# Input x loaded as channels by tokens, sums of squares by a product with ones, first two key products paced by channel blocks

**Profiler page.** How to read it: one execution, slowest core, us unless ns; L and a number is a source line. 1 busy time by engine, 2 the same in 40 slices (tenths; PEclk the granted TensorE clock), 3 DMA queues, 4 the chain that set the end, 5 groups by cost and what they waited for, 6 DMA issues and landing times.

```text
span 532.9 us, 19648 instructions; the slowest of 8 cores (519.7 to 532.9 us)
## 1 busy us (share of the span) xinstructions
PE 462.2 (87%) x8817; PEld 352.5 (66%) x8817; DVE 233.2 (44%) x555; ACT 165.8 (31%) x388; POOL 134.2 (25%) x201
## 2 busy tenths in 40 slices
PE   2699988779889999879889887997799999998896
PEld 1598987538777777657568565675576667766541
DVE  3943769525455666523483832231333123321230
ACT  5723482753325343222332311001101034323220
POOL 1340020434551752484370540020010000000000
PEclk9999989988989999879889988999958999999999
DMA  8951221614101623230400458464865889999820
GB/s 259 333 169 42 83 76 45 213 61 158 45 2 50 193 82 86 77 92 4 160 2 3 161 163 276 161 215 153 288 222 189 346 315 319 335 322 312 305 98 21
DMA packets 24046, 85.74 MB, mean 161 GB/s; under 512 B 2691, under 2 KB 3867, under 8 KB 23835
## 3 DMA queue, kind: packets, MB, share of 16 engines
q1 hardware_dynamic: 23963, 84.49, 48.0%
HBM read 83.94 MB, written 0.27 MB: 158 GB/s over the span
## 4 chain that ended last, share of the span: by engine, by line
PE 74%; DVE 9%; issue 9%; ACT 4%; POOL 2%; DMA 2%; DVEq 0%; POOLq 0%; ACTq 0%
PE g_bank L860 19%; PE g_bank L856 9%; PE g_bank L919 5%; PE g_bank L867 4%; PE g_bank L930 3%; PE d_bank L1022 3%; PE d_bank L992 3%; PE d_bank L827 3%; PE d_bank L841 2%; PE d_bank L1035 2%; PE d_bank L1040 2%; DVE dnc L1691 2%; PE g_bank L925 2%; PE d_bank L1060 2%; PE d_bank L1106 1%
## 5 line engine op out<-in xcount | busy, mean ns | idle before, releaser
L2158 POOL TENSOR_TENSOR nm<-nn,cst 128x256 f32<-128x256 f32 x72 | 49.9, 694 | 62.7 <-PE d_bank L994 40.6
L1924 DVE TENSOR_TENSOR yx<-yx,d_bank 128x512 f32<-128x512 f32 x48 | 31.2, 683 | 43.3 <-PE d_bank L1035 41.9
L1691 DVE SCALAR_TENSOR_TENSOR dnc<-g_bank,par,dnc 128x270 f32<-128x270 f32 x64 | 28.9, 494 | 24.7 <-ACT dnc L1406 23.9
L1578 ACT COPY wx<-d_bank 128x256 f32<-128x256 f32 x48 | 15.5, 375 | 70.9 <-PE d_bank L994 70.6
L860 PE MATMUL g_bank<-raw,hown_tok 128*32 128x256 f32 x464 | 34.1, 401 | 3.1 <-issue 3.1
L2023 DVE SCALAR_TENSOR_TENSOR u_c<-d_bank,par,u_c 128x64 f32<-128x64 f32 x44 | 9.5, 278 | 52.8 <-ACT u_c L1602 52.6
L1628 DVE TENSOR_TENSOR w_lo<-raw,w_hi 128x1024 fp32r<-128x1024 f32 x18 | 23.0, 1286 | 18.2 <-ACT w_hi L1360 18.2
L919 PE MATMUL g_bank<-hT_hi,w_hi 128*128 128x274 f32 x128 | 28.2, 303 | 3.2 <-DVE dnc L1691 1.8
L992 PEld LDWEIGHTS d_bank<-yx,nm 64*64 64x64 f32 x480 | 18.1, 145 | 17.9 <-issue 15.9
L992 PE MATMUL d_bank<-yx,nm 64*64 64x64 f32 x480 | 22.4, 236 | 8.1 <-issue 7.2
L919 PE MATMUL g_bank<-hT_lo,w_hi 128*128 128x274 f32 x128 | 27.6, 298 | 0.0
(11 more groups left out here) (411 smaller groups left out, 1119.7 us busy)
## 6 DMA issues: line engine op xcount, KB each, us to landing
raw<-in_stream SPq DMA_DIRECT2D x76, 512.0 KB, 5.3
raw_more<-in_stream SPq DMA_DIRECT2D x35, 512.0 KB, 7.2
raw_late<-in_stream SPq DMA_DIRECT2D x21, 512.0 KB, 7.8
raw_chain<-in_stream SPq DMA_DIRECT2D x12, 512.0 KB, 7.4
xt<-in_xs SPq DMA_DIRECT2D x5, 512.0 KB, 8.0
cst<-in_consts SPq DMA_DIRECT2D x1, 1777.0 KB, 20.3
mx<-in_mem SPq DMA_DIRECT2D x1, 1024.0 KB, 10.0
bias<-bias_rows SPq DMA_DIRECT2D x1, 664.1 KB
```

Of the source, the lines that this page charges most:

```text
L1691: ins = v.scalar_tensor_tensor(y, g_filled(fg + b)[:, j:j + n], param("conv", j * 12 + (c + 4) % 12), y, ALU.mult, ALU.add)
L1924: free(v.tensor_tensor(y, y, filled(f)[:, :], ALU.subtract), f)
L2158: say(g_.tensor_tensor(nm[:, b, l % 2], nn[:, b], four(pair_mask(l)), ALU.mult), nm_made)
```

**Timings so far.**

| what | value |
|---|---|
| median of 3 runs | 535.87 us |
| profiled execution, its own time | 534.86 us |
| its span, slowest core | 532.9 us |
| spans of the 8 cores | 519.7 to 532.9 us |
| TensorE matmul busy | 462.2 us, 87% |
| VectorE busy | 233.2 us, 44% |
| ScalarE busy | 165.8 us, 31% |
| GpSimd busy | 134.2 us, 25% |
| granted TensorE clock, slowest core | 0.941 |
| TensorE busy in 20 to 25 us | 2.70 of 5 us |
| TensorE busy in 50 to 70 us | 20.00 of 20 us |
| TensorE busy in 70 to 90 us | 16.13 of 20 us |

**Task.**

```python
def rmsnorm(x, g):
    y = x * lax.rsqrt(jnp.mean(x * x, axis=-1, keepdims=True) + EPS)
    return y * g

h = rmsnorm(x, norm_mix_g)                       # x (1, 512, 1024)
aq, ak, av, dq, dk, dv, dz, db, da, mq, gates = _split(h @ w_in, IN_SPLITS)
...
qkv = silu(dwconv_centred(concat([dq, dk, dv]), dn_conv_w))   # 5 taps
beta = sigmoid(db)
g = -exp(a_log) * softplus(da + dt_bias)
...                                              # three mixers, merge, gated MLP
```

**Modification.** x comes from the host as 8 blocks of 128 channels by 548 tokens. The squares of a block are made on ScalarE (even blocks) or VectorE (odd blocks), and products with a matrix of ones add them up over the channels, the sum standing in every partition. VectorE forms the mean, ScalarE the root, VectorE the reciprocal, all as 128 by 548. VectorE then scales block by block, ScalarE rounds the high part and VectorE subtracts the low part. The products dn 0 and dn 1 are cut into 8 pieces by channel block; a piece of dn 0 waits for its block alone, and dn 1 follows four blocks behind. The step "ba_w" now stands behind dn 1; before, it stood between dn 0 and dn 1. The splits of the first three weights move too.

```diff
-    order = [("xn", 0), ("xn", 1), ("x", 0), ("xn", 2), ("x", 1), ("xn", 3), ("x", 2), ("xn", 4), ("x", 3), ("x", 4), ("hown",), ("hkey",)]
+    order = [("xsq", k) for k in range(KT)] + [("ss",), ("rs",), ("h", 0)]
+    first, second = pieces("dn", 0), pieces("dn", 1)
+    for k in range(KT):
+        order += ([("h", k + 1)] if k + 1 < KT else []) + [("split", k), first[k]] + (second[k - LAG:k - LAG + 1] if k >= LAG else [])
+    order += second[KT - LAG:] + [("hown",), ("hkey",)]
-    beside = {0: [("ba_w",)], 1: pieces("bap") + [("bias_a",)], 2: [("baT",)], ...
-    for c in range(8):
-        order += pieces("dn", c) + beside.get(c, [])
+    beside = {1: [("ba_w",)] + pieces("bap") + [("bias_a",)], 2: [("baT",)], ...
+    for c in range(1, 8):
+        order += (pieces("dn", c) if c > 1 else []) + beside.get(c, [])
...
-FIRST_SPLITS = [ORDER.index(st) for st in (("x", 3), ("x", 4), ("hkey",))]
+FIRST_SPLITS = [ORDER.index(st) for st in (("h", 0), ("split", 1), ("split", 5))]
...
 # sync
+            for k in range(KT):
+                sync.dma_start(xT[:, k, :], W["xs"][k]).then_inc(x_in[k], 16)
...
 # tensor
+                elif kind == "xsq":
+                    k, fs = a[0], D_FIRST[("ss",)]
+                    pe.wait_ge(x_squared, k + 1)
+                    for b in range(2):
+                        last = mm(db[(fs + b) % D_N][:, 0:BANK_W], ones[:], x_squares[:, k, b * BANK_W:(b + 1) * BANK_W], start=k == 0, stop=k == KT - 1)
...
+                if key == ("dn", 0):
+                    pe.wait_ge(h_split, part_ + 1)
...
 # scalar
+                    if k % 2 == 0:
+                        act.wait_ge(x_in[k], 16)
+                        if k:
+                            act.wait_ge(x_squared, k)
+                        activation(x_squares[:, k, :], xT[:, k, :], ACT.Square).then_inc(x_squared, 1)
...
+                elif kind == "rs":
+                    for b in range(2):
...
+                        activation(half, half, ACT.Sqrt).then_inc(x_root, 1)
+                elif kind == "split":
+                    act.wait_ge(h_scaled, a[0] + 1)
+                    copy(hT_hi[:, a[0], :], xT[:, a[0], :]).then_inc(h_high, 1)
...
 # vector
+                    if k % 2:
+                        dve.wait_ge(x_in[k], 16)
+                        dve.wait_ge(x_squared, k)
+                        v.tensor_tensor(x_squares[:, k, :], xT[:, k, :], xT[:, k, :], ALU.mult).then_inc(x_squared, 1)
+                elif kind == "ss":
...
+                        ins = v.tensor_scalar(x_rs[:, b * BANK_W:(b + 1) * BANK_W], bank[:, 0:BANK_W], 1.0 / D, EPS, ALU.mult, ALU.add)
+                elif kind == "rs":
...
+                        ins = v.reciprocal(half, half)
+                elif kind == "h":
+                    k = a[0]
+                    v.scalar_tensor_tensor(xT[:, k, :], xT[:, k, :], param("mix", k), x_rs[:], ALU.mult, ALU.mult).then_inc(h_scaled, 1)
+                elif kind == "split":
+                    k = a[0]
+                    dve.wait_ge(h_high, k + 1)
+                    v.tensor_tensor(hT_lo[:, k, :], xT[:, k, :], hT_hi[:, k, :].bitcast(F), ALU.subtract).then_inc(h_split, 1)
```

More of the change, by code:

```diff
@@ L50 @@
 CONV_W = BANK_W - 2 * HALO
-XT = 5
 OWN_COLS = OWN_W
@@ L59 @@
 BIAS_N = KEYS + T
-X_COL = [0] + [OWN_W + P * t for t in range(XT - 1)]
-X_N = [OWN_W] + [P] * (XT - 2) + [XW - OWN_W - P * (XT - 2)]
 UP_BLOCKS = 2 * D_FF // 512
@@ L164 @@
 PARAM_COLS, PARAM_AT = {}, 0
-for PARAM, WIDTH in (("conv", TAPS * 12), ("mq", 1), ("mk", 1), ("aq", 1), ("ak", 1), ("do", 1), ("ffn_conv", 3 * 4 * UP_BLOCKS),
+for PARAM, WIDTH in (("conv", TAPS * 12), ("mix", KT), ("mq", 1), ("mk", 1), ("aq", 1), ("ak", 1), ("do", 1), ("ffn_conv", 3 * 4 * UP_BLOCKS),
                      ("ffn_bias", 4 * UP_BLOCKS), ("a_log", 16), ("dt", 16), ("sink", AH)):
@@ L198 @@
 G_FILLS = {"dn": 2, "bap": 2, "akv": 3, "mkv": 2, "down": 1}
-D_FILLS = {"x": 2, "mx": 2, "baT": 1, "gates_b": 1, "nat": 1, "kT": 5, "qcT": 1, "qT": 1, "bias_a": 1, "aT": 3, "attn_s": 4, "attn_p": 3, "attn_o": 1,
+D_FILLS = {"ss": 2, "mx": 2, "baT": 1, "gates_b": 1, "nat": 1, "kT": 5, "qcT": 1, "qT": 1, "bias_a": 1, "aT": 3, "attn_s": 4, "attn_p": 3, "attn_o": 1,
            "mqT": 1, "mkT": 2, "mscore": 2, "mtrans": 2, "mout": 1, "decs": 1, "dec": 2, "levw": 1, "levy": 1, "uw": 1, "mn": 2,
@@ L210 @@
 LANE_APART = 7
+LAG = 4
 BURST = 12
@@ L215 @@
 QUAD = ("aq", "mq", "dq", "z", "gate", "by", "wout", "up")
-PARTS = dict({kind: 3 for kind in QUAD}, mkv=6, akv=12)
+PARTS = dict({kind: 3 for kind in QUAD}, mkv=6, akv=12, dn=8)
 PIECE_US = {"akv": 7.8}
@@ L280, in walk_order @@
 def walk_order():
-    order = [("xn", 0), ("xn", 1), ("x", 0), ("xn", 2), ("x", 1), ("xn", 3), ("x", 2), ("xn", 4), ("x", 3), ("x", 4), ("hown",), ("hkey",)]
+    order = [("xsq", k) for k in range(KT)] + [("ss",), ("rs",), ("h", 0)]
[3 more added lines that the diff above has]
+    order += second[KT - LAG:] + [("hown",), ("hkey",)]
     natural = [("nat", 0, t) for t in range(TILES)]
-    beside = {0: [("ba_w",)], 1: pieces("bap") + [("bias_a",)], 2: [("baT",)], 3: [("gates_s",)], 4: [("gates_a",)], 5: natural, 6: [("dnnorm", 0)]}
-    for c in range(8):
-        order += pieces("dn", c) + beside.get(c, [])
+    beside = {1: [("ba_w",)] + pieces("bap") + [("bias_a",)], 2: [("baT",)], 3: [("gates_s",)], 4: [("gates_a",)], 5: natural, 6: [("dnnorm", 0)]}
+    for c in range(1, 8):
+        order += (pieces("dn", c) if c > 1 else []) + beside.get(c, [])
     others = halves("mkv", 1)
@@ L359 @@
         if PART == (0, 0):
-            G_FIRST[KEY], U_FIRST[KEY] = G_AT, len(UNITS)
+            G_FIRST[KEY], U_FIRST[KEY] = G_AT, KEY[1] if KEY[0] == "dn" else len(UNITS)
             G_AT += G_FILLS.get(KEY[0], 1)
@@ L497, in encoder_layer @@
         raw_late = place("raw_late", [P, RAW_MORE[2], UNIT], late0)
-        xt = place("xt", [P, XT, D], x0)
+        xT = place("xT", [P, KT, XW], x0)
         hT_hi = place("hT_hi", [P, KT, XW], l0, R)
-        hT_lo = after("hT_lo", [P, KT, XW], R)
+        x_squares = place("x_squares", [P, KT, XW], at_end[0])
+        hT_lo = place("hT_lo", [P, KT, XW], at_end[0] - 4 * KT * XW, R)
         dnc0 = at_end[0]
@@ L520, in encoder_layer @@
         early_end = at_end[0]
-        g_mix = place("g_mix", [P, D], dnc0)
-        scr = after("scr", [P, D])
+        x_rs = place("x_rs", [P, XW], dnc0)
+        ones = after("ones", [P, P])
         dec = place("dec", [P, 4, 2, HB, CHUNK], l0)
@@ L615, in encoder_layer @@
         act_step, dve_step, pool_step, pe_step = (signal(n) for n in ("act_step", "dve_step", "pool_step", "pe_step"))
[L616 to L620, removed]
+        x_in = [signal(f"x_in{k}") for k in range(KT)]
+        ident_in, params_in, consts_in, mem_in, gmem_in, ba_in, table_in, bias_out, bias_in, xo_in, gffn_in, stored = (signal(n) for n in (
+            "ident_in", "params_in", "consts_in", "mem_in", "gmem_in", "ba_in", "table_in", "bias_out", "bias_in", "xo_in", "gffn_in", "stored"))
+        table_ready, ss_made, var_made, sqrt_made, m_scaled, part_hi, hown_made = (signal(n) for n in (
+            "table_ready", "ss_made", "var_made", "sqrt_made", "m_scaled", "part_hi", "hown_made"))
+        ones_made, x_squared, x_root, h_scaled, h_high, h_split = (signal(n) for n in (
+            "ones_made", "x_squared", "x_root", "h_scaled", "h_high", "h_split"))
         hkey_made = signal("hkey_made")
@@ L635, in encoder_layer @@
         SIG = {"g_full": g_full, "unit_used": unit_used}
-        ROOTS = {st: i for i, st in enumerate(st for st in ORDER if st[0] in ("xn", "mxn", "dnnorm", "anorm", "mqnorm", "osum", "x2norm") or st == ("mknorm", 1))}
-        ROOT_SS = {st: i for i, st in enumerate(st for st in ORDER if st[0] in ("xn", "mxn"))}
+        ROOTS = {st: i for i, st in enumerate(st for st in ORDER if st[0] in ("mxn", "dnnorm", "anorm", "mqnorm", "osum", "x2norm") or st == ("mknorm", 1))}
+        ROOT_SS = {st: i for i, st in enumerate(st for st in ORDER if st[0] == "mxn")}
         HI_AT, hi_count = {}, 0
         for st in ORDER:
-            if st[0] in ("x", "mx"):
+            if st[0] == "mx":
                 HI_AT[st] = hi_count
@@ L743, in _ @@
             done = min(RAW_N, n_units)
-            for u in range(FIRST_LOADS):
+            for u in range(3):
+                load_unit(u)
+            sync.dma_start(cst[:, 0:ident], W["consts"][:, 0:ident]).then_inc(ident_in, 16)
+            for u in range(3, FIRST_LOADS):
                 load_unit(u)
@@ L750, in _ @@
                 load_unit(u)
[L752 to L755, removed]
+            sync.wait_ge(h_split, KT)
             sync.dma_start(g_mem[:], W["mem_norm_g"].to_broadcast([P, D])).then_inc(gmem_in, 16)
@@ L940, in ready_for @@
                 if kind in ("dn", "bap", "akv"):
-                    if key == ("dn", 0):
-                        evacuated(D_FIRST[("x", XT - 1)])
-                        evacuated(D_FIRST[("x", XT - 1)] + 1)
```

(62 more changed lines are left out.)

**Estimate beforehand.** TensorE, hardly idle from the beta/alpha product to about 70 us, carries that product's start to the end. dn 0's end near 33 plus 11.3 us puts it near 44, about 5 us later: 540.8 us, between 535.0 and 546.5.

**Outcome.** Run time went up by 1.6%.

The changed kernel took 543.5 us in the median of 4 runs (538.55 to 546.41); the kernel before took 534.88 us beside it. The ratio is 1.0159, with a 95% interval of 1.0111 to 1.0207: slower by 8.5 us (5.9 to 11.1). The profiled execution of the changed kernel was the fastest of its four (538.55 us, span 536.8 us), so the two spans differ by less than the medians do; the start of the kernel, where the change acts, is read from the traces.

What follows compares the result with a forecast made beforehand.

Steps and rivals of the forecast that it cites:

- The mechanism: ba_w behind both key-product convolutions on VectorE delays the beta/alpha product to near 44 us, about 5 us later.
- the front: Work up to the key products: dn 0 ends near 33 us, dn 1 near 36.5, 2.5 us sooner than before.
- The gap: Between dn 0's end and the beta/alpha product: 11.3 us of ScalarE and VectorE work, leaving TensorE a 7 us gap.
- The clock after the gap: At the beta/alpha product: the first product after TensorE idleness runs slower, which may cost another 1 to 2 us.
- The return later: After the front: earlier slack may give back as much as the slow restart costs, 1 to 2 us.
- The way to another end: VectorE's 19 operations take 11 us from SBUF, the beta/alpha product starts near 38.5, kernel 534.5 us, not slower.
- the expected gain: At the end of dn 1: forty transposes and dn 0's wait for all of x removed; TensorE 2.5 us sooner.

**Why the forecast held, and where its terms were off.**

**The main cause.** The changed kernel is 8.5 us slower because the step that splits the weight of the beta/alpha product was moved from between the first two key products to behind the second. Engines walk one list in order, so on VectorE this instruction of 0.42 us now stands behind two convolutions (3.72 and 3.71 us) and two weight splits (1.24 and 1.22 us), while TensorE, done with both key products near 40.0 us, waits 7.3 us for it on every core, where it waited 0.2 or 0.3 us before. In the median of the eight cores the second key product ends 0.3 us later than before (39.9 against 39.6 us) and the beta/alpha product starts 7.3 us later (47.2 against 39.9), so nearly all of that delay is the wait. With the step put ahead of the convolutions and all else of the change kept, the kernel was 1.9 us (0 to 4.0) slower than before; with only this step moved in the old kernel, it was 8.3 us (5.8 to 10.8) slower. Both directions give the same answer.

**The forecast.** It said 540.8 us, between 535.0 and 546.5; 543.5 us was measured. It gave slower by over 1% a chance of 0.46 and within 1% one of 0.47, so it left the two even; the measured 1.6% was the former. The mechanism was the one that came. The difference that it forecast was 4.9 us, counted from the 535.87 us then known, and 8.5 us was measured: the term that fell short is the front, which it had 2.5 us quicker than before.

- *The gap.* From dn 0's end to the beta/alpha product 11.3 us were summed from two convolutions, two splits, ScalarE's first tap and the small split. It was 11.1 us (36.20 to 47.30), and TensorE's wait was 7.3 us where 7 were said.
- *The clock after the gap.* 1 to 2 us were allowed. The product took 7.56 us in place of 6.23, 1.3 us more, with the granted clock at 0.50 from 45 to 50 us, the 1.2 GHz level, after TensorE had stood idle from 40.0 us. In the median of the eight cores its first to its last high-by-high matmul took 7.3 us in place of 5.4, so 1.9 us more. Its matmuls took up to 433 ns there and 288 ns at full clock. The Trainium skill, in "TensorE: Matmul & The Clock Gate", section "What's actually happening", says that the throttled state is the default and activity releases it; the trace agrees, with 0.50 behind the idle stretch and 0.99 granted from 50 to 70 us, when TensorE is busy throughout. With the gap down to 1.0 us the product ran in 6.23 us, with 1.00 granted.
- *The front was forecast too quick.* The products with ones were to end at 13.1 us, paced by TensorE from the first landing; they ended at 15.34. The sum had 8.4 us for them; they took 10.7 from 4.63 us. TensorE was the pace, as forecast, with one wait of 0.36 us between, but most of its first ten matmuls here stood 0.46 us apart and the later ones 0.23, and the sum went by one pace throughout. The last block's squares, ready at 14.08 us, cost next to nothing: TensorE was busy with the block before until 14.2. Mean, root and reciprocal were put at about 2 us and took 4.57 (15.34 to 19.91): the two reciprocals of 128x274 alone filled 3.59 us. Against this, VectorE's stretch behind them was put at 16.5 us and took 14.4 (19.93 to 34.30). Together the second key product, dn 1, ended near 40.0 us: 1.0 us later than on the slowest core before, 0.3 us later in the median of the eight cores, where a gain of 2.5 us had been forecast. Taking the reciprocals out moved the beta/alpha product ahead by 3.2 us, to 44.14 us, close to the forecast 44, though the forecast had counted the reciprocals in.
- *The return later.* A slack that gives back 1 to 2 us after the front was allowed for in the forecast. The runs together show none: a delay of 9.2 us at the end of the beta/alpha product and one of 8.5 us (5.9 to 11.1) in the total agree without it. The one profiled execution of the changed kernel did end only 5.2 us later than the one before, in the mean of the eight cores; it was the fastest of its four, the others have no trace, and so whether some of them get time back stays open.
- *The way to another end*, VectorE doing its eight scalings, eight subtractions and three splits in 11 us, so that nothing is lost, did not come: a scaling of 128x548 took 0.78 us and a subtraction 0.72, and they took 14.4 us with the splits.

**Where the expected gain went.** Forty transposes and the wait of dn 0 for the whole of x are gone, yet the second key product ends no sooner. In the new front VectorE, with ScalarE's root between, sets the time from 15.37 us to 34.30, and the matmuls of dn 0 wait for it, 9.9 us in five waits, 8.0 of them ahead of the first block. On each of the eight cores the second key product ends 5.7 or 5.8 us after VectorE's last low part. TensorE's transposes were not what this stretch was short of: in the kernel before they themselves waited 13.1 us for VectorE's scaling. With ba_w in its early place the change is worth nothing that these runs can tell from zero or a small loss: 1.0036 (0.9999 to 1.0074), and there the beta/alpha product starts about 1 us later than in the old kernel, after a wait of 1.0 us for PSUM banks that dn 0's convolution frees at 40.7 us. The interleaving is behind that wait: dn 0 now ends only 4 us before dn 1 (36.0 and 39.8 us there), where it ended 6 us before it in the old kernel (32.9 and 39.0), so its convolution is done later.

**What to carry to other kernels.**

When a list of steps that all engines walk in order is rearranged, look at what each short step now stands behind on its own engine, and who waits for it: here 0.42 us of work in the wrong place cost 8.3 us (5.8 to 10.8) by itself, and the whole rewritten front 1.9 us (0 to 4.0). Put small preparations that need only early data into time in which their engine would wait anyway; here VectorE waited 2.87 us for dn 0's end and ScalarE's first tap, and the step fitted there. Before work is taken from an engine, ask what that engine waits for: here TensorE lost forty transposes and gained no time, since VectorE, for which it waited, was done no sooner.

**What the runs showed that was not expected.**

A reciprocal on VectorE was far dearer than the operations around it. The instructions on one tile in the changed kernel (count: duration in ns, least, median and most; when):

```profile
L1759 DVE TENSOR_SCALAR x_rs<-d_bank x2: 432/438/443, 15.4 to 15.7; 128x274 f32<-128x274 f32 x2
L1489 ACT ACTIVATE x_rs<-x_rs x2: 431/432/433, 15.8 to 16.2; 128x274 f32<-128x274 f32 x2
L1765 DVE RECIPROCAL x_rs<-x_rs x2: 1806/1836/1866, 16.3 to 18.1; 128x274 f32<-128x274 f32 x2
```

For the same 274 columns it took 4.2 times as long as the multiply and add (1836 against 438 ns); on the single columns of the old kernel it took 165 ns, so its price there could not be seen. The Trainium skill, in "VectorE: DVE Perf Modes", section "First, the fixed hardware budget", says that the reciprocal is an iterated divide with a repeat count of 8. It gives no time for it; the 4.2 times are this trace's. Since the sums now stand in every partition, the same 548 values are inverted 128 times over.

The issue of eight loads from one queue also took time: in the timeline the eight issues of x fill 4.04 us of the sync engine's queue, about 0.5 us each, and the loads of parameters and weights are issued behind them.
